# A two-block transformer: the first block's projections, gates and top-k put in another order, modulation columns on TensorE

## The chip, the core and the metric

The kernel runs on one core of a Trainium2 chip. TensorE (PE) does matmuls, VectorE (DVE) and ScalarE (ACT) elementwise work, GpSimd (POOL) and SyncE (SP) mostly issue DMAs here. The metric is the device time of one execution in microseconds (us).

## The reference

Two transformer blocks over 256 tokens of width 1024, all fp32. The first one, to which the change belongs:

```python
mod = silu(c) @ w_ada + b_ada                       # 6 x 1024: shift, scale, gate of mix and of ffn
h = modulate(rmsnorm(x, norm_mix_g), sh_m, sc_m)
q, k, v, qi, ki, wi, u, ga, gb = split(h @ w_in)    # 512 x3, 512, 64, 8, 1024, 1024, 1024 columns
# index scores: per token, 8 heads of 64, one shared key
score = sum_j wi_j * relu(qi_j @ ki.T / 8)          # causal; the 64 largest of a row are kept
y_attn = softmax(q @ k.T / 8 - slope * dist, kept keys) @ v     # 8 heads of 64
z = depthwise_conv31(u_a * sigmoid(u_g)) + b_dw     # 512 channels
y_conv = silu(layernorm(z))
x = x + g_m * ((sigmoid(ga) * (y_attn @ w_attn_proj) + sigmoid(gb) * (y_conv @ w_conv_proj)) @ w_out)
h = modulate(rmsnorm(x, norm_ffn_g), sh_f, sc_f)
x = x + g_f * ((silu(a) * b) @ w_ffn_out),  a, b = split(h @ w_ffn_in)
```

The second block has a like projection (IN2), two attentions (called b and d), a cross attention (CQ, CO), projections (OUT2) and a feed-forward (FFN2).

## The kernel before

**Tiles.** Tokens lie in two tiles t of 128. An fp32 product is made of three products of fp32r halves: activations are kept as a_hi and a_lo, weights as w_hi and w_lo. The unit of work is a *piece*: two k-tiles of 128 by 512 columns, 12 matmuls of 128x512 (lines 456 to 458: hi·hi, lo weights, lo activations). A *slab* of 512 output columns is four pieces; its sums collect in two PSUM banks, one for each t, and two such pairs take turns.

**A piece's path.** SP loads the weights into raw_weights (two pieces a load). ScalarE makes w_hi by a copy (line 915), VectorE w_lo by a subtraction (line 1228), TensorE multiplies. w_hi and w_lo are rings of four: ScalarE's conversion of piece q waits until piece q-4 is used (semaphore piece_used), VectorE's waits for hi_ready, TensorE for lo_ready. When a slab is complete ScalarE evicts its banks (slab_out, one 512-column copy for each t), and the slab after the next waits for that (acc_free).

**Order.** Each engine's program is written out by hand, so that the order in the code is the order on the engine; semaphores tie them together. In the first block TensorE does: the small slab (ki, wi), the slabs u and its gate, q, k, v, qi in loops; then the transposes of qi, ki, q, u (turn4, line 518), 16 index logits (line 599, with a relu on ScalarE, line 1044, and a weighted sum into score on VectorE, line 1425), the transposes of k; gate slab 6; the sums of the mix gate's modulation over partitions (reduce_gate, line 576, and 16 one-column matmuls, line 611); gate slab 7. Meanwhile VectorE finds the 64 largest of each row by eight rounds of MAX8 and MATCH_REPLACE (lines 1455, 1458) with convolution taps between them (line 1442, one tap for 128 channels and 256 tokens an operation). Then come the attention's 16 steps (h, t), tag a1_: scores (line 625), on VectorE bias (1491), scaled and biased scores with their maximum (1478) and its negation (1482), on ScalarE exp (1059), on TensorE transposes of the probabilities (634) and values (641). One of the eight pieces of gate slabs 8 and 9 follows every second step, and six taps every step. Then the conv branch's layernorm (sums by matmuls with mean512, lines 670 and 679, power on POOL, spread 692), the attention projection PA, the conv projection PC, merging with the gates, the transposes of the merged rows (705), the output projection OUT1, and the feed-forward FFN1.

**Modulation.** VectorE makes the rows of w_ada weighted by c (ada_ops, lines 1288 and 1291: one operation for a k-tile of 512 columns, 8 for a slab of 512, 12 slabs), from 1 MB blocks that POOL loads two ahead (line 414). Slabs 0 to 3 are the mix shift and scale, 4 and 5 the mix gate, 6 to 9 the feed-forward's shift and scale, 10 and 11 its gate. For shift and scale the sum over partitions is a run of one-column matmuls (lines 549 and 611) that leaves them as columns.

## Time and profile before

| what | us |
|---|---|
| three executions | 1103.8, 1099.97, 1104.61 (median 1103.8) |
| the profiled execution | 1100.57 |
| its span | 1098.9 |
| busy in it: PE / DVE / ACT / POOL | 952.4 / 658.4 / 475.8 / 27.6 |

The page of the profile gives for each engine the time in which it is busy, the costliest groups of instructions by line, and the DMA issues. A row such as "L1228 DVE ... x277 | 338.3, 1223 | 303.1 <-ACT ..." reads: 277 instructions of line 1228, 338.3 us busy, 1223 ns each, and 303.1 us of idle time ahead of them that mostly ended with ScalarE's w_hi. A table by windows gives the busy time of each engine in a stretch, and the granted clock of TensorE as a share of 2.4 GHz.

### The profile page before, as it was taken

The page shows a single profiled execution, that of the slowest core. Times are in us where ns is not written, and L with a number is a line of the kernel's source. Part 1 is how long each engine was busy: PE and PEld are TensorE (multiplying, and loading weights), DVE is VectorE, ACT ScalarE, POOL GpSimd, SP SyncE. Part 2 cuts the span into 40 slices and gives each one's busy share as a digit, 9 for nine tenths or more (in the row PEclk, how much of TensorE's full clock was granted, in tenths as well). Part 3 has the DMA queues.
Part 4 walks back from the last instruction along what each step waited for, and adds up shares of the span by engine and source line. Part 5 has one row for each costly group of instructions (what it writes and reads, how often), then busy time and mean ns, then how long its engine had stood idle before and what let it go on. Part 6 is the DMA issues. An engine that isn't in the chain of part 4 may idle for free.

```text
span 1098.9 us, 12188 instructions
## 1 busy us (share of the span) xinstructions
PE 952.4 (87%) x4205; PEld 773.1 (70%) x4205; DVE 658.4 (60%) x1074; ACT 475.8 (43%) x704; POOL 27.6 (3%) x40
## 2 busy tenths in 40 slices
PE   1998997958799799999959989866898999999896
PEld 1877885845577688877848866545677778888785
DVE  1975987799765555555764753444754355555443
ACT  3523544234443544443333445544444455555331
POOL 1110110000000000000000000000000000000000
PEclk9995997868898899999979989888999999999998
DMA  9893993321334555554833541222445045555440
GB/s 344 281 328 121 353 361 128 100 78 39 115 115 136 182 184 187 191 191 156 303 115 115 192 153 51 102 77 77 172 133 171 4 154 177 178 183 188 157 150 38
DMA packets 101542, 178.02 MB, mean 162 GB/s; under 512 B 5222, under 2 KB 51419, under 8 KB 101498
## 3 DMA queue, kind: packets, MB, share of 16 engines
q1 hardware_dynamic: 94682, 151.23, 41.2%
q0 software_dynamic: 6816, 26.22, 6.6%
q8 instruction: 26, 0.43, 0.2%
q14 instruction: 18, 0.15, 0.0%
HBM read 176.39 MB, written 1.05 MB: 161 GB/s over the span
## 4 chain that ended last, share of the span: by engine, by line
PE 55%; issue 26%; DVE 12%; ACT 4%; DMA 2%; SPq 0%; POOL 0%; DVEq 0%; POOLq 0%; ACTq 0%
PE bank L456 14%; PE bank L457 13%; PE bank L458 13%; PE bank L753 5%; DVE conv_out L1442 2%; DVE w_lo L1228 2%; ACT w_hi L915 2%; DMA tap_rows<-in_w_dw 1%; PE bank L497 1%; DVE ada_acc L1291 1%; PE bank L599 1%; PE bank L625 1%; PE bank L518 1%; PE bank L866 1%; DMA ada_raw<-in_w_ada 1%
## 5 line engine op out<-in xcount | busy, mean ns | idle before, releaser
L1228 DVE TENSOR_TENSOR w_lo<-raw_weights,w_hi 128x1024 fp32r<-128x1024 f32 x277 | 338.3, 1223 | 303.1 <-ACT w_hi L915 302.3
L915 ACT ACTIVATE w_hi<-raw_weights 128x1024 fp32r<-128x1024 f32 x277 | 293.0, 1060 | 407.7 <-PE bank L458 330.4
L456 PE MATMUL bank<-w_hi,a_hi 128*128 128x512 f32 (+1 forms) x944 | 386.6, 410 | 25.1 <-DVE a_lo L1753 6.0
L457 PE MATMUL bank<-w_lo,a_hi 128*128 128x512 f32 (+1 forms) x944 | 378.3, 401 | 0.0
L458 PE MATMUL bank<-w_hi,a_lo 128*128 128x512 f32 (+1 forms) x944 | 377.9, 400 | 0.0
L456 PEld LDWEIGHTS bank<-w_hi,a_hi 128*128 128x128 f32 x944 | 187.2, 198 | 71.9 <-issue 28.0
L458 PEld LDWEIGHTS bank<-w_hi,a_lo 128*128 128x128 f32 x944 | 185.8, 197 | 39.7
L457 PEld LDWEIGHTS bank<-w_lo,a_hi 128*128 128x128 f32 x944 | 186.9, 198 | 36.6
L1291 DVE SCALAR_TENSOR_TENSOR ada_acc<-ada_raw,row_stats,ada_acc 128x512 f32<-128x512 f32 (+1 forms) x84 | 63.0, 750 | 5.7 <-DMA ada_raw<-in_w_ada 4.0
L753 PE MATMUL bank<-w_hi,ff_hi 128*128 128x512 f32 x176 | 55.4, 397 | 6.3 <-DVE hidden_rows L1615 3.2
L753 PE MATMUL bank<-w_lo,ff_hi 128*128 128x512 f32 x176 | 55.0, 394 | 0.0
L753 PE MATMUL bank<-w_hi,ff_lo 128*128 128x512 f32 x176 | 54.8, 393 | 0.0
L1442 DVE SCALAR_TENSOR_TENSOR conv_out<-conv_in,conv_taps_T,conv_out 128x256 f32<-128x256 f32 x120 | 51.0, 477 | 0.0
L753 PEld LDWEIGHTS bank<-w_hi,ff_hi 128*128 128x128 f32 x176 | 33.0, 189 | 14.2 <-DVE hidden_rows L1615 3.6
L753 PEld LDWEIGHTS bank<-w_hi,ff_lo 128*128 128x128 f32 x176 | 33.6, 191 | 7.2
L753 PEld LDWEIGHTS bank<-w_lo,ff_hi 128*128 128x128 f32 x176 | 33.3, 189 | 7.0
L1067 ACT ACTIVATE probabilities_T<-bank 128x128 f32<-128x128 f32 (+1 forms) x32 | 10.6, 331 | 38.3 <-PE bank L634 38.3
L414 POOL DMA_DIRECT2D ada_raw<-in_w_ada x24 | 18.2, 759 | 301.2 <-DVE ada_acc L1291 292.4
L1059 ACT ACTIVATE probabilities<-masked_scores,row_stats 128x128 f32<-128x128 f32 (+1 forms) x32 | 14.5, 453 | 25.2 <-DVE row_stats L1482 25.2
L1478 DVE CUSTOM_DVE_ANT_0 masked_scores<-bank,bias_tile 128x128 f32<-128x128 f32 (+1 forms) x32 | 11.5, 358 | 23.2 <-issue 11.6
L634 PE MATMUL bank<-constants,probabilities 128*128 128x128 f32 x48 | 12.7, 322 | 14.0 <-ACT probabilities L1059 13.8
L926 ACT ACTIVATE scaled_rows<-x_residual 128x1024 f32<-128x1024 f32 x12 | 12.8, 1081 | 15.7 <-DVE x_residual L1579 15.7
(218 smaller groups left out, 691.1 us busy)
## 6 DMA issues: line engine op xcount, KB each, us to landing
raw_weights<-in_w_in SPq DMA_DIRECT2D x40, 1024.0 KB, 5.2
ada_raw<-in_w_ada POOLq DMA_DIRECT2D x24, 1024.0 KB, 6.3
raw_weights<-in_w_ffn_in SPq DMA_DIRECT2D x44, 512.0 KB, 4.6
raw_weights<-in_w_gate_up SPq DMA_DIRECT2D x44, 512.0 KB, 4.3
raw_weights<-in_w_ffn_out SPq DMA_DIRECT2D x9, 1024.0 KB, 4.9
raw_weights<-in_w_down SPq DMA_DIRECT2D x9, 1024.0 KB, 4.9
raw_weights<-in_w_ckv SPq DMA_DIRECT2D x8, 1024.0 KB, 11.7
raw_weights<-in_w_out SPq DMA_DIRECT2D x8, 1024.0 KB, 4.9
```

The source lines that it names most:

```text
L414: pool.dma_start(ada_raw[:, n % 2, :].rearrange("p (k n) -> p k n", k=4), slab_src(w2["w_ada"], 4 * k, s)).then_inc(ada_landed[n % 2], 16)
L456: pe.matmul(ps, hi[:, kt, ts], wh, start=start, stop=False)
L457: pe.matmul(ps, hi[:, kt, ts], wl, start=False, stop=False)
L458: return pe.matmul(ps, lo[:, kt, ts], wh, start=False, stop=stop)
L634: last = pe.transpose(bank[6][:, kt * P:(kt + 1) * P], p_work[:, n % 2, 0, kt * P:(kt + 1) * P], ident)
L753: last = pe.matmul(bank[2 * t + c][:], lhs[:, kt, ts], w[:, c * W:(c + 1) * W], start=(kt == 0 and n == 0), stop=(kt == KF - 1 and n == 2))
L915: act.activation(w_hi[:, q % RING, 0:m], raw[:, b % RAW, half * PIECE:half * PIECE + m], ACT.Copy)\
L926: act.activation(junk[:, t, :], src[:, t, :], ACT.Square, accum_out=stat[:, t:t + 1])\
L1059: act.activation(p_work[:, n % 2, 0, 0:keys], s_work[:, n % 2, 0, 0:keys], ACT.Exp, bias=stat[:, 34 + n % 2:35 + n % 2], accum_out=stat[:, ...
L1228: dve.tensor_tensor(w_lo[:, q % RING, 0:m], raw[:, b % RAW, half * PIECE:half * PIECE + m], w_hi[:, q % RING, 0:m], ALU.subtract).then_inc ...
L1291: o = dve.scalar_tensor_tensor(out=slot, in0=w, scalar=c, in1=slot, op0=ALU.mult, op1=ALU.add)
L1442: dve.scalar_tensor_tensor(out=conv_out[:, g, :], in0=conv_in[:, g, k:k + SEQ], scalar=taps[:, g, k:k + 1], in1=conv_out[:, g, :], op0=ALU ...
```

## The change

The first block's part up to OUT1 is written anew, and a few things for both blocks:

- Slabs come in the order u, u's gate, qi, q, k, v, then the four gate slabs. The turns, the logits, the index scores, the top-k rounds and the first taps stand between the pieces of slabs 2 to 5.
- All 16 gate pieces go into the attention's steps: one in each of steps 0 to 12, none, one and two in the last three (FILL). VectorE has seven taps in steps 0 to 10 and one in step 11 (A1_TAPS). The gates are evicted as they are, and four large ScalarE operations make their sigmoids after the attention.
- Shift and scale of the feed-forward (slabs 6 to 9 of w_ada, 32 ada_ops of VectorE) become matmuls: ada_columns, line 602 after, is a run of 32 one-column matmuls over two 1 MB blocks of 256 columns (ada_columns_105 and _106 in SBUF), with silu(c) as the column that is multiplied. There are four runs: behind the second piece of slab 3, the first of slab 4, the second of slab 5, and between the first two scores of the attention and its first transposes. POOL loads the eight blocks once their predecessors are used (columns_used).
- The layernorm of the conv branch stands in steps 12 to 15, the conv projection ahead of PA, with tiles of its own for its halves (conv_hi, conv_lo).
- Within a piece the loop over t is now outside, so that tile 0's sums are complete half a piece earlier; a semaphore acc_done lets its eviction, residual or gating start then. This holds for all slabs and projections of both blocks and the feed-forward's end.
- The negation of the maximum is gone in the attentions a1, b (16 steps each) and d (8): scores are scaled by a negative factor and reduced by a minimum, and exp scales by -1.
- SP issues its loads in a straight program in place of two loops; POOL loads 16 blocks for ada_ops and 8 for ada_columns where it loaded 24 for ada_ops.

On TensorE, behind the last slab of the loop, before: the eight transposes of qi, two of ki, 16 of q and u, then the logits (kiT, qiT), eight of k, and the next gate piece.

```order
L518 MATMUL bank<-constants,z_projected 128x128 x8
L585 MATMUL bank<-constants,ki_twice 128x128 x2
L518 MATMUL bank<-constants,z_projected 128x128 x16
L599 MATMUL bank<-kiT,qiT 128x128 x8
L599 MATMUL bank<-kiT,qiT 128x256 x8
L518 MATMUL bank<-constants,z_projected 128x128 x8
L456 MATMUL bank<-w_hi,a_hi 128x512
L457 MATMUL bank<-w_lo,a_hi 128x512
L458 MATMUL bank<-w_hi,a_lo 128x512
```

After, behind slab 3's first piece: qi's turn, then a piece, a column run (L602), three logits, and the next piece.

```order
L538 MATMUL bank<-constants,z_projected 128x128 x8
L474 MATMUL bank<-w_hi,a_hi 128x512
...
L474 MATMUL bank<-w_hi,a_hi 128x512
L475 MATMUL bank<-w_lo,a_hi 128x512
L476 MATMUL bank<-w_hi,a_lo 128x512
L602 MATMUL bank<-row_stats,ada_columns_105 128x1 x16
L602 MATMUL bank<-row_stats,ada_columns_106 128x1 x16
L616 MATMUL bank<-kiT,qiT 128x128 x3
L474 MATMUL bank<-w_hi,a_hi 128x512
L475 MATMUL bank<-w_lo,a_hi 128x512
L476 MATMUL bank<-w_hi,a_lo 128x512
```

The logits and turns that stood in one block of their own now stand in groups behind single pieces, and a run of 32 one-column matmuls has come in between.

On TensorE at the start of the attention, before (L625 scores, L634 transposes of probabilities, L456 to L458 the first gate piece, in step 1):

```order
L625 MATMUL bank<-kT,qT 128x128
L625 MATMUL bank<-kT,qT 128x256
L634 MATMUL bank<-constants,probabilities 128x128
L625 MATMUL bank<-kT,qT 128x128
L634 MATMUL bank<-constants,probabilities 128x128 x2
L625 MATMUL bank<-kT,qT 128x256
L456 MATMUL bank<-w_hi,a_hi 128x512
L457 MATMUL bank<-w_lo,a_hi 128x512
L458 MATMUL bank<-w_hi,a_lo 128x512
```

After (L681 and L690 are the scores and transposes):

```order
L681 MATMUL bank<-kT,qT 128x128
L681 MATMUL bank<-kT,qT 128x256
L602 MATMUL bank<-row_stats,ada_columns_105 128x1 x16
L602 MATMUL bank<-row_stats,ada_columns_106 128x1 x16
L690 MATMUL bank<-constants,probabilities 128x128
L681 MATMUL bank<-kT,qT 128x128
L474 MATMUL bank<-w_hi,a_hi 128x512
L475 MATMUL bank<-w_lo,a_hi 128x512
L476 MATMUL bank<-w_hi,a_lo 128x512
```

The fourth column run stands between the first scores and the first transpose, and the first gate piece already in step 0.

On VectorE, a step of the attention, before (L1491 bias, L1478 scores with their maximum, L1482 negation, L1442 taps):

```order
L1491 SCALAR_TENSOR_TENSOR bias_tile<-constants,score 128x128
L1478 ISA masked_scores,row_stats<-bank,bias_tile 128x128
L1478 ISA row_stats 128x1
L1482 TENSOR_SCALAR row_stats<-row_stats 128x1
L1442 SCALAR_TENSOR_TENSOR conv_out<-conv_in,conv_taps_T,conv_out 128x256 x6
L1491 SCALAR_TENSOR_TENSOR bias_tile<-constants,score 128x256
```

After (L1637 scores with their minimum, L1504 taps, L1626 the bias of the step that follows, L1323 the conversion of a gate piece):

```order
L1637 ISA masked_scores,row_stats<-bank,bias_tile 128x128
L1637 ISA row_stats 128x1
L1504 SCALAR_TENSOR_TENSOR conv_out<-conv_in,conv_taps_T,conv_out 128x256
L1626 SCALAR_TENSOR_TENSOR bias_tile<-constants,score 128x256
L1504 SCALAR_TENSOR_TENSOR conv_out<-conv_in,conv_taps_T,conv_out 128x256 x6
L1323 TENSOR_TENSOR w_lo<-raw_weights,w_hi 128x1024
L1637 ISA masked_scores,row_stats<-bank,bias_tile 128x256
```

The negation is gone, the next step's bias has moved in behind one tap, a tap more and a conversion stand in each step.

The diff, cut to its core:

```diff
+IN1_COLS = (C_U, C_U + W, C_QI, C_Q, C_K, C_V, C_GA, C_GA + W, C_GB, C_GB + W)
...
+FILL = (1,) * 13 + (0, 1, 2)
+A1_TAPS = (7,) * 11 + (1,)
...
+        def ada_column_block(m):
+            if m < 2:
+                pool.wait_ge(nt["lo"], 4 * F_OF[N_H1] + 4)
+            else:
+                pool.wait_ge(sem["columns_used"], m - 1)
+            c0 = 6 * W + m * 2 * P
+            pool.dma_start(ada_cols[m % 2][:], w2["w_ada"].rearrange("(k p) n -> p k n", p=P)[:, :, c0:c0 + 2 * P])\
+                .then_inc(cols_landed[m % 2], 16)
...
-            for kk in range(2):
-                kt = 2 * j + kk
-                for t in range(TT):
-                    last = mm3(bank[2 * (u % 2 if pair is None else pair) + t][:], kbase + kt, t, a_hi, a_lo,
+            for t in range(TT):
+                if j == 0 and u >= 2 and hidden is None:
+                    pe.wait_ge(acc_free[t], (u - (pair is None) if free is None else free) + i * 2)
+                for kk in range(2):
+                    kt = 2 * j + kk
+                    last = mm3(bank[2 * (u % 2 if pair is None else pair) + t][:], kbase + kt, t, hi, lo,
                                wh[:, kk, :], wl[:, kk, :],
                                kt == 0, kt == 2 * n - 1)
+                if t == 0 and j == n - 1 and counted:
+                    last.then_inc(acc_done, 1)
             last.then_inc(piece_used, 1)
...
-        pe.wait_ge(acc_free[0], U_IN1 + 6)
-        pe.wait_ge(acc_free[1], U_IN1 + 6)
-        turn4(4, C_QI, z, sem["t1"])
-        pe.wait_ge(sem["ki_copied"], 1)
-        for t in range(TT):
-            last = pe.transpose(bank[2][:, t * P:(t + 1) * P], ki2[:, t, :, :].rearrange("p a d -> p (a d)"), ident)
-        last.then_inc(sem["t1"], 1)
-        turn4(0, C_Q, z, sem["t1"])
-
-        pe.wait_ge(sem["glu"], TT)
-        turn4(6, C_U, z, sem["conv_turned"])
-
-        pe.wait_ge(sem["t1_copied_act"], 2)
-        pe.wait_ge(sem["t1_copied_dve"], 1)
-        for n, (t, h) in enumerate([(t, h) for t in range(TT) for h in range(HEADS)]):
-            keys = P * (t + 1)
-            if n >= 2:
-                pe.wait_ge(sem["relu_done"], n - 1)
-            half = slice(64 * (h % 2), 64 * (h % 2) + 64)
-            pe.matmul(bank[4 + n % 2][:, 0:keys], qiT[half, h // 2, t * P:(t + 1) * P], kiT[half, 0:keys],
-                      start=True, stop=True).then_inc(sem["logits"], 1)
-        pe.wait_ge(sem["relu_done"], 16)
-        turn4(4, C_K, z, sem["t1"])
...
-        reduce_gate(8 * 10, 0)
-        for j in range(16):
-            last = pe.matmul(bank[4][:, j:j + 1], ada_acc[:, 2 + j // 4, (j % 4) * P:(j % 4 + 1) * P], ones[:, 0:1],
-                             start=True, stop=True)
-        last.then_inc(sem["ada_reduced"], 1)
-        slab(P_IN1 + 28, U_IN1 + 7)
...
+        def ada_columns(s, b):
+
+            for m in (2 * s, 2 * s + 1):
+                pe.wait_ge(cols_landed[m % 2], 16 * (m // 2 + 1))
+                for n in range(2):
+                    c = 2 * (m % 2) + n
+                    for k in range(KD):
+                        last = pe.matmul(bank[b][:, c:c + 1], ada_cols[m % 2][:, k, n * P:(n + 1) * P],
+                                         stat[:, 8 + k:9 + k], start=(k == 0), stop=(k == KD - 1))
+                last.then_inc(sem["columns_used"], 1)
...
+        for s in range(6):
+            for j in range(4):
+                piece(P_IN1 + 4 * s + j, U_IN1 + s, j, 4)
+                if (s, j) == (1, 1):
+                    pe.wait_ge(sem["ki_copied"], 1)
+                    for t in range(TT):
+                        last = pe.transpose(bank[4][:, t * P:(t + 1) * P], ki2[:, t, :, :].rearrange("p a d -> p (a d)"),
+                                            ident)
+                    last.then_inc(sem["ki_turned"], 1)
+                elif (s, j) == (2, 0):
+                    pe.wait_ge(sem["ki_moved"], 1)
+                    reduce_gate(8 * 6, 0, 4).then_inc(sem["ada_reduced"], 1)
+                elif (s, j) == (2, 1):
+                    pe.wait_ge(sem["glu"], TT)
+                    turn4(6, C_U, z, sem["conv_turned"])
+                elif (s, j) == (3, 0):
+                    evicted(2)
+                    pe.wait_ge(sem["gate_copied"], 1)
+                    turn4(4, C_QI, z, sem["qi_turned"])
+                elif (s, j) == (3, 1):
+                    pe.wait_ge(sem["conv_in"], 2)
+                    ada_columns(0, 6)
+                    pe.wait_ge(sem["qi_moved"], 2)
+                    logits(0, 3)
+                elif (s, j) == (3, 2):
+                    logits(3, 6)
+                elif (s, j) == (3, 3):
+                    logits(6, 8)
+                elif (s, j) == (4, 0):
+                    logits(8, 10)
+                    ada_columns(1, 7)
+                    logits(10, 11)
+                elif (s, j) == (4, 1):
+                    logits(11, 13)
+                    evicted(3)
+                    pe.wait_ge(sem["mod_copied"], 3)
+                    turn4(6, C_Q, z, sem["q_turned"])
+                    logits(13, 14)
+                elif (s, j) == (4, 2):
+                    logits(14, 16)
+                elif (s, j) == (5, 0):
+                    evicted(4)
+                    pe.wait_ge(sem["q_moved"], 2)
+                    turn4(6, C_K, z, sem["k_turned"])
+                elif (s, j) == (5, 1):
+                    pe.wait_ge(sem["relu_done"], 16)
+                    ada_columns(2, 4)
...
+            if first is not None:
+                first()
             for n in range(len(STEPS)):
                 turn_p(n)
                 if n + 2 < len(STEPS):
                     scores(n + 2)
-                if between is not None and n % 2:
-                    between(n // 2)
+                if between is not None:
+                    between(n)
...
+        def gate_pieces(n):
+
+            for j in range(filled(n), filled(n + 1)):
+                piece(P_IN1 + 24 + j, U_IN1 + 6 + j // 4, j % 4, 4, pair=1)
+            if n == 12:
+                pe.wait_ge(sem["conv_done"], 4 * TAPS)
+                pe.wait_ge(sem["mod_copied"], 5)
+                for g in range(CG):
+                    last = pe.matmul(bank[7][:, 0:SEQ], mean512, conv_out[:, g, :], start=(g == 0), stop=(g == CG - 1))
+                last.then_inc(sem["ln_mean"], 1)
+            elif n == 13:
+                pe.wait_ge(sem["ln_square"], 1)
+                for t in range(TT):
+                    for g in range(CG):
+                        last = pe.matmul(bank[7][:, t:t + 1], conv_sq[:, g, t * P:(t + 1) * P], mean512[:, 0:1],
+                                         start=(g == 0), stop=(g == CG - 1))
+                last.then_inc(sem["ln_sumsq"], 1)
+            elif n == 14:
+                pe.wait_ge(sem["ln_diagonal"], 1)
+                pe.matmul(bank[7][:, 0:SEQ], ones, conv_sq[:, 0, :], start=True, stop=True).then_inc(sem["ln_spread"], 1)
+
+        def last_modulation():
+
+            pe.wait_ge(sem["k_moved"], 2)
+            ada_columns(3, 7)
+
+        evicted(5)
+        pe.wait_ge(sem["mod_copied"], 4)
+        pe.wait_ge(sem["k_moved"], 2)
+        attention("a1_", qT, kT, C_V, 0, gate_pieces, last_modulation)
...
-            act.wait_ge(piece_used, p + 1 + i * 8)
             for t in range(TT):
+                if t == 0:
+                    act.wait_ge(acc_done, u + 1 + i * 2)
+                else:
+                    act.wait_ge(piece_used, p + 1 + i * 8)
...
-                dve.tensor_tensor_reduce(s_work[:, n % 2, 0, 0:keys], bank[4 + n % 2][:, 0:keys], bias, DH ** -0.5,
-                                         -3e38, ALU.add, ALU.max, stat[:, 32 + n % 2:33 + n % 2])\
+                dve.tensor_tensor_reduce(s_work[:, n % 2, 0, 0:keys], bank[4 + n % 2][:, 0:keys], bias, -DH ** -0.5,
+                                         3e38, ALU.add, ALU.min, stat[:, 32 + n % 2:33 + n % 2])\
                     .then_inc(event(tag, "max"), 1)
-                dve.wait_ge(*after(tag, "max", n + 1))
-                dve.tensor_scalar(stat[:, 34 + n % 2:35 + n % 2], stat[:, 32 + n % 2:33 + n % 2], -1.0, None, ALU.mult)\
-                    .then_inc(event(tag, "negmax"), 1)
                 if between is not None:
...
+        for n, (h, t) in enumerate(STEPS):
+            keys = P * (t + 1)
+            dve.wait_ge(*after("a1_", "scores", n + 1))
             dve.wait_ge(*after("a1_", "bias", n + 1))
-            return bias_t[:, 0:keys]
-
-        second_modulation()
-
-        def taps_and_weights(n):
-            conv_taps(6)
-            if n >= 5 and n % 2:
-                conv(P_IN1 + 36 + (n - 5) // 2)
-
-        dve.wait_ge(sem["top_step"], step)
-        softmax_steps("a1_", selected_bias, taps_and_weights)
-        conv(P_IN1 + 42, 2)
-        assert taps_done[0] == CG * TAPS
+            if n >= 2:
+                dve.wait_ge(*after("a1_", "exp", n - 1))
+            dve.tensor_tensor_reduce(s_work[:, n % 2, 0, 0:keys], bank[4 + n % 2][:, 0:keys], bias_t[:, 0:keys],
+                                     -DH ** -0.5, 3e38, ALU.add, ALU.min, stat[:, 32 + n % 2:33 + n % 2])\
+                .then_inc(event("a1_", "max"), 1)
+            here = A1_TAPS[n] if n < len(A1_TAPS) else 0
+            conv_taps(min(here, 1))
+            if n + 1 < len(STEPS):
+                selected_bias(n + 1)
+            conv_taps(max(here - 1, 0))
+            if n:
+                conv(P_IN1 + 28 + filled(n - 1), FILL[n - 1])
```

## Rows read from the trace of the kernel before

**Rows 1.** Page: costliest groups (busy us, mean ns, idle before), DMA issues (KB, us).

```profile
L1228 DVE TENSOR_TENSOR w_lo<-raw_weights,w_hi 128x1024 fp32r<-128x1024 f32 x277 | 338.3, 1223 | 303.1 <-ACT w_hi L915 302.3
L915 ACT ACTIVATE w_hi<-raw_weights 128x1024 fp32r<-128x1024 f32 x277 | 293.0, 1060 | 407.7 <-PE bank L458 330.4
...
ada_raw<-in_w_ada POOLq DMA_DIRECT2D x24, 1024.0 KB, 6.3
```

**Rows 2.** Windows: start:end length, busy PE PEld DVE ACT POOL, clock, DMA, GB/s.

```profile
124.40:167.60 43.20, 43.18 (x191) 35.43 (x189) 37.59 (x46) 21.97 (x25) 5.26 (x7) 1.00 1.01 366
167.60:190.00 22.40, 16.71 (x67) 12.46 (x68) 15.28 (x33) 10.01 (x24) 0.00 (x0) 0.69 0.33 108
190.00:221.90 31.90, 31.90 (x132) 25.59 (x131) 25.66 (x75) 8.41 (x9) 0.00 (x0) 0.84 0.27 87
221.90:230.60 8.70, 0.04 (x1) 0.07 (x1) 8.63 (x24) 3.32 (x4) 0.00 (x0) 0.62 0.43 135
230.60:290.80 60.20, 49.44 (x201) 36.15 (x202) 57.02 (x164) 24.33 (x60) 0.00 (x0) 0.83 0.16 56
290.80:302.40 11.60, 7.09 (x35) 6.16 (x35) 6.87 (x11) 5.32 (x7) 0.71 (x1) 0.71 0.43 154
302.40:326.20 23.80, 23.80 (x100) 19.50 (x99) 15.06 (x17) 10.48 (x12) 0.00 (x0) 0.93 0.35 111
326.20:333.00 6.80, 2.55 (x18) 2.31 (x15) 5.78 (x8) 2.54 (x4) 0.00 (x0) 0.77 0.68 217
sum 208.60, PE 174.72 PEld 137.66 DVE 171.88 ACT 86.38 POOL 5.97; mean PE 21.84 PEld 17.21 DVE 21.49 ACT 10.80 POOL 0.75
```

**Rows 3.** Timeline of TensorE (start, duration): two matmuls at each clock level.

```profile
101.30 0.63 PE L456 MATMUL bank<-w_hi,a_hi 128*128 128x512 f32 x1
101.72 0.63 PE L457 MATMUL bank<-w_lo,a_hi 128*128 128x512 f32 x1
...
104.86 0.39 PE L456 MATMUL bank<-w_hi,a_hi 128*128 128x512 f32 x1
105.09 0.39 PE L457 MATMUL bank<-w_lo,a_hi 128*128 128x512 f32 x1
```

**Rows 4.** Groups of TensorE by line, 99.87 to 333 us: logits, turns, gate sums.

```profile
L599 PE MATMUL bank<-kiT,qiT 64*128 64x128 f32 (+1 forms) x32 | 10.0, 528 | 0.9 <-ACT relu_tile L1044 0.9
...
L518 PE MATMUL bank<-constants,z_projected 128*128 128x128 f32 x40 | 7.4, 353 | 4.2 <-ACT z_projected L1002 2.2 <-DVE z_projected L1519 1.6 <-ACT relu_tile L1044 0.5
...
L576 PE MATMUL bank<-ada_acc,constants 128*128 128x512 f32 x4 | 1.9, 591 | 0.0
```

**Rows 5.** One-column matmuls of lines 611 and 679: count, min/median/max ns, first and last start.

```profile
L611 PE MATMUL bank<-constants,ada_acc x12: 250/250/250, 204.8 to 206.0; 128*128 128x1 f32 x12
...
L679 PE MATMUL bank<-constants,conv_sq x16: 352/352/373, 296.6 to 299.8; 128*128 128x1 f32 x16
```

**Rows 6.** Windows around line 611: during the run, at its end, behind it.

```profile
204.06:206.90 2.84, 2.84 (x28) 2.84 (x26) 2.84 (x11) 0.57 (x2) 0.00 (x0) 1.00 0.31 121
207.00:208.10 1.10, 1.10 (x7) 1.10 (x7) 1.03 (x3) 0.00 (x0) 0.00 (x0) 0.50 0.00 0
208.10:213.70 5.60, 5.60 (x14) 4.44 (x15) 3.11 (x10) 0.03 (x1) 0.00 (x0) 0.50 0.85 289
```

**Rows 7.** Windows: two attention steps without a gate piece.

```profile
247.39:250.05 2.66, 2.45 (x15) 1.57 (x13) 2.59 (x9) 1.27 (x4) 0.00 (x0) 1.00 0.00 0
```

**Rows 8.** Timeline of VectorE: taps, then a step of 256 keys, the conversion behind it.

```profile
244.92 2.45 DVE L1442 SCALAR_TENSOR_TENSOR conv_out<-conv_in,conv_taps_T,conv_out 128x256 f32<-128x256 f32 x6
247.29 0.42 DVE L1491 SCALAR_TENSOR_TENSOR bias_tile<-constants,score 128x256 f32<-128x256 f32 x1
...
250.65 1.22 DVE L1228 TENSOR_TENSOR w_lo<-raw_weights,w_hi 128x1024 fp32r<-128x1024 f32 x1
```

**Rows 9.** Timeline of VectorE: negation in d, residuals at FFN2's end.

```profile
723.49 0.17 DVE L1727 TENSOR_SCALAR component_stats<-component_stats 128x2 f32<-128x2 f32 x1
...
1088.48 2.48 DVE L1579 TENSOR_TENSOR x_residual<-bank,x_residual 128x512 f32<-128x512 f32 x4 [8.56 <-PE bank L753]
```

522 lines of the change are left out of this document (296 added, 226 removed).

## The prediction

> **What bounds the kernel now.** I read first the busiest lines of the page, then a table of windows over the stretch that the change rebuilds, then single instructions inside it. On the page the pieces' two conversions are long lines, w_lo on VectorE with 1223 ns each and w_hi on ScalarE with 1060 ns, but both idle mostly for the engine ahead of them [rows 1]. So TensorE sets the pace, except where VectorE has other work. The table by stage shows where that is [rows 2]. It covers 124.4 to 333.0 us, that is slabs u to qi, the logits and index scores, the gate slabs 6 and 7 with top-k, the entry of the attention, the attention, the conv branch's normalization with PA's wait, PA and PC, and the merge up to OUT1's first matmul. Slabs and projections hold TensorE busy throughout (43.18 of 43.20, 31.90 of 31.90, 23.80 of 23.80). It idles 5.7 us among the logits, 8.7 at the entry, 10.8 in the attention, 4.5 in the normalization and 4.3 in the merge: 174.72 of 208.60 busy. At the entry VectorE is busy 8.63 of 8.70 with the last modulation columns, and in the attention 57.02 of 60.20. These two the change wants to empty. The granted clock is the third reading: its mean is 0.62 to 0.84 in six of the eight stages, and a matmul of 128x512 starts every 0.427 us at half clock (1.2 GHz) and every 0.227 us at full (2.4 GHz) [rows 3]. A piece of 12 is 2.72 us at full.
>
> **The change part by part.** I add up the same stretch of the new kernel along TensorE's order up to the attention. VectorE's whole work of the first four stages is 37.59 + 15.28 + 25.66 + 8.63 = 87.2 us [rows 2], less the 24 us of (c) 63, and now stands beside 24 pieces, their small work and three column runs, by (a) to (c) 65 + 14 + 39 = 118 us of TensorE.
>
> (a) 40 pieces at full clock: 40 x 2.72 = 108.8. That is 24 in slabs 0 to 5 and 16 in the attention, in place of 32 ahead of it and 8 in it.
>
> (b) Small work between the pieces: four turns of 8 transposes (40 in 7.4 us busy), 16 logits (10.0 busy, with records that overlap), two gate sums (1.9 for two pairs before), the turn of ki [rows 4]. I take 5.9 + 7 + 1.7 + 0.5 = 15. The waits of before among them (5.7) are gone if ScalarE copies during the next piece; the price with that cover gone is again 5.7, for the range.
>
> (c) The modulation columns. Removed: 32 VectorE operations of some 750 ns, 24 us, of which 8.6 stood open at the entry [rows 2]. Added: four runs of 32 one-column matmuls on TensorE, each between two pieces, thus on the path. fp32 matmuls leave two records each: 16 of them stand as 32 records at L611. At full clock such records start 0.11 us apart (12 in 204.8 to 206.0), at half 0.21 (16 in 296.6 to 299.8) [rows 5]. A run of 64 is thus 7.0 us at full and 13.4 at half. Which one: L611 begins at 204.06 behind a slab. To 206.90 the clock is 1.00, with TensorE busy 2.84 of 2.84; from 207.00 it is 0.50, though TensorE is still busy all the time (1.10 of 1.10), and the dense matmuls behind it stay at 0.50 until 213.70: 14 starts in 5.60 us, where full clock takes 14 x 0.227 = 3.2, so 2.4 are lost [rows 6]. By this I take for each run 2.9 us at full (27 records) and 37 x 0.21 = 7.8 at half, 10.7, and 2.4 in the piece behind it: 4 x 13.1 = 52.4. Bounds: 4 x 7.0 = 28.0 if the clock holds, 4 x (13.4 + 2.4) = 63.2 if a run starts at half. I take the value of L611, the same form of operation in the same place between dense pieces.
> The Trainium skill, "TensorE: Matmul & The Clock Gate", section "LDWEIGHTS (loading the stationary operand)", gives a weight load as its columns over 1.2, in ns, so 107 ns for 128 columns, with no word on the clock. The trace agrees at full clock (0.11) and differs at half (0.21); by the page alone the runs would be about 27 us and the total near 1093 with full-clock pieces, an estimate from that page.
>
> (d) Entry of the attention. The 8.63 us of VectorE are gone. Left: the last piece's conversion wait and two evictions, taken as twice the 1.06 of a conversion [rows 1], 2.2; the two score matmuls, 1.2; a first step without a piece's cover, 1. Sum 4.4 (bounds: the scores alone, 1.2, and the 8.7 of before). The last run of (c) stands here too, and hides the first softmax.
>
> (e) Attention. A step's own matmuls: two steps without a piece took 2.66 us [rows 7], so 16 x 1.33 = 21.3. A VectorE step of 256 keys was 3.36 us before (starts 247.29 and 250.65), six taps take 2.37 of a step (244.92 to 247.29) [rows 8]; with 128 keys it is shorter, so 3.2 in the mean. The removed negation saves 0.17, by the same operation elsewhere [rows 9]; added are a seventh tap, 0.39, and w_lo in nearly every step, 1.2: about 4.6. TensorE's step is 2.72 + 1.33 = 4.05, so VectorE sets nine of the steps that have seven taps, 9 x 0.55 = 5. Three evictions, which the next gate slab waits for in the same banks, add half a conversion each, 1.4. Sum 6.4 beside (a).
>
> (f) Normalization of the conv branch: its operations are the same, now inside steps 12 to 15 and with the conv projection ahead of PA. I leave the 11.60 of before and add 2.4, a piece at half behind the one-column sums: 14. If the steps hide the waits it is 9.5.
>
> (g) Merge to OUT1: 6.80 [rows 2] plus the turn of y1, now between the projections, 1.5: 8.3. Deferred sigmoids lie on ScalarE beside PA and PC and cost nothing as long as those pieces last.
>
> Sum: 108.8 + 15 + 52.4 + 4.4 + 21.3 + 6.4 + 14 + 8.3 = 230.6, against 208.6: +22.0.
>
> (h) Elsewhere. The negation removed in d: 8 x 0.17 = 1.4; in b 16 of them, mostly beside pieces, 0.6. The half-slab signal lets tile 0's eviction start half a piece (1.36) earlier: at the end of the second feed-forward the four residuals take 2.48 us [rows 9], of which two now lie beside matmuls, 1.2; at three output projections 0.4 each, 1.2. FFN1's end gains nothing, its gate rows stand in front. Sum -4.4 (-1 to -6). The straight SP loop has the same loads. POOL's eight 1 MB column loads take the place of 8 slab loads of the same size; such a load lands in 6.3 us [rows 1], and three or more pieces of 2.72 stand between a block's release and its next run, so I cost blocks 0 to 5 at nothing; with that cover gone each run would wait one load.
>
> Net +17.6 on the profiled execution's 1100.6 (span 1098.9 and 1.7 around it), 1118. The three times shown are 1100.0 to 1104.6, median 1103.8, so by that median the forecast is +14, or 1.3%.
>
> **The rivals.** First, not slower: the clock holds at 2.4 GHz through the runs, since TensorE is never idle there. Then a run is 7.0 (-14.8 in all), no piece behind runs at half (-9.6), and the 2.4 of (f) and some of its sums go too (-4): 28.4 less, 1089.7. It decides when some 60% of the 28 us at half is absent. For it: most dense stretches sit at 1.00. Against it: L611 is just this case, and fell while busy. The Trainium skill, the same page, section "Part 1: The HAM clock gate", says that the gate is set by how busy the engine has been and that idleness throttles it; by that rule this rival holds. The trace disagrees at L611 (busy 1.10 of 1.10 at 0.50).
>
> Second, no change: the clock falls in two of the four runs alone, since a run's surroundings differ (the first and third stand among pieces, the second among logits, the last behind a wait). Each run that keeps it saves 10.7 - 7.0 = 3.7 and the 2.4 behind it: 1118 - 12 = 1106. If (f) gives back its 4.5 as well it is 1101.5. For it speaks that stretches of the trace with like work differ in clock (0.84 and 0.93 in two dense stages) [rows 2], against it that nothing tells the runs of the change from L611.
>
> Third, slower still: POOL issues column block 7 only once the third run is through with block 5, and before the last run stand just two pieces and the entry, some 11 us. A load of 6.3 fits there alone; beside the gate slabs' loads it may not, and then the last run, and ScalarE's and VectorE's first steps behind it, wait up to one load more: 1124. If the runs begin at half as well (63.2 in place of 52.4), it is 1129, with both 1135.
>
> That the change does not do what it says is excluded: the order of the instructions shows the runs, logits and turns between the pieces.
>
> **How the numbers follow.** Forecast 1118 (1108 to 1123): 0.45. Slower still, 1123 to 1135: 0.17. No change, 1097 to 1108: 0.16. Clock held, 1088 to 1097: 0.22. A measurement of this kernel tells about 0.5% (5.5 us) from no change. So slower by over that 0.62, within it 0.16, faster 0.22. The range takes in 1092 (the middle of the first rival) to 1134 and leaves out about 2 in 10; the likeliest case's own range is 1108 to 1123.
>
> **What would show it.** L602's four runs last 10.7 us each, with the granted clock 1.00 and then 0.50 in each, and the next piece's matmuls start 0.43 us apart. Slab 5 ends some 97 us after slab 0's start at 124, so near 221, the first attention score stands near 223 and OUT1's first matmul near 354 (before: 333). A VectorE step in the attention is 4.6. Runs of 7 us with clock 1.00 would prove the forecast wrong toward 1090; an L602 that waits for its load, or a wait in front of logits on ScalarE's conversions, wrong toward 1125.

## The result and the profile after

The changed kernel takes 1110.0 us (median of 9 executions), the kernel before 1103.2 (9 executions): the ratio is 1.0071, with a 95% interval of 1.0050 to 1.0092. It is slower by about 8 us, by just more than the half per cent that can be told from no change. The forecast was slower, 1118, with a range of 1092 to 1134: the direction and the main cost held, and the size was some 8 us too large: +14 us against the old median was forecast, and the change costs about half of that.

First the head of the page and the one new line among the costly groups (columns as in [rows 1]):

```profile
span 1107.7 us, 12368 instructions
...
PE 983.3 (89%) x4429; PEld 804.6 (73%) x4429; DVE 628.5 (57%) x1002; ACT 481.4 (43%) x716; POOL 28.7 (3%) x40
...
L602 PE MATMUL bank<-row_stats,ada_columns 128*128 128x1 f32 x256 | 43.4, 306 | 0.0
```

VectorE is busy 29.9 us less than before, TensorE 30.9 us more. The column runs are 43.4 us of TensorE; its other work took 12.5 us less of busy time. The table by stage of the changed kernel, columns as in [rows 2]: slabs 2 to 5 with logits, runs and top-k; the wait at the entry; scores and the last run; steps 0 to 12; step 13 and the piece of step 14; the end of the attention and the first conv pieces; the rest of the projections; the merge up to OUT1.

```profile
124.40:217.40 93.00, 91.68 (x454) 76.56 (x452) 55.34 (x129) 30.09 (x49) 5.30 (x6) 0.83 0.55 187
217.40:219.60 2.20, 0.00 (x0) 0.01 (x1) 2.17 (x8) 2.10 (x4) 0.00 (x0) 1.00 0.00 0
219.60:234.00 14.40, 14.38 (x69) 14.07 (x69) 10.12 (x29) 1.71 (x3) 0.00 (x0) 0.54 0.22 73
234.00:290.90 56.90, 54.27 (x235) 40.92 (x235) 45.45 (x112) 24.82 (x56) 0.00 (x0) 0.97 0.31 105
290.90:307.10 16.20, 11.76 (x50) 10.00 (x49) 5.34 (x12) 3.15 (x9) 0.71 (x1) 0.68 0.20 66
307.10:321.10 14.00, 13.56 (x71) 11.32 (x69) 7.46 (x9) 11.74 (x16) 0.00 (x0) 1.00 0.27 78
321.10:339.60 18.50, 16.98 (x76) 13.64 (x75) 13.76 (x17) 10.20 (x12) 0.00 (x0) 1.00 0.58 200
339.60:346.40 6.80, 2.55 (x17) 2.31 (x15) 5.74 (x8) 2.59 (x4) 0.00 (x0) 0.79 0.66 215
sum 222.00, PE 205.19 PEld 168.84 DVE 145.36 ACT 86.40 POOL 6.01; mean PE 25.65 PEld 21.10 DVE 18.17 ACT 10.80 POOL 0.75
```

The stretch begins at the same 124.4 us in both kernels and holds the same 40 pieces; it took 208.6 [rows 2] and takes 222.0, 13.4 more. The spans differ by 8.8, so 4.6 us were won elsewhere. TensorE idles 16.8 us in the stretch in place of 33.9: the idle time that the change went after is mostly gone, 8.7 to 2.2 at the entry and 10.8 in the attention's 16 steps to 2.6 in the first 13 of them (steps 13 to 15 now hold the layernorm's wait of 4.4). What was bought with it costs more. Windows around the runs (same columns) show how: the first run until the clock falls, its rest, the piece behind it, the piece behind the third run, and the run at the attention's start.

```profile
144.41:149.00 4.59, 4.59 (x43) 4.59 (x42) 4.14 (x9) 1.06 (x1) 0.66 (x1) 1.00 0.29 84
149.10:153.80 4.70, 4.70 (x25) 4.68 (x24) 0.00 (x0) 0.00 (x0) 0.12 (x1) 0.50 1.01 368
155.70:160.20 4.50, 4.50 (x13) 3.35 (x12) 1.16 (x4) 0.28 (x1) 0.00 (x0) 0.60 0.67 231
...
209.80:213.50 3.70, 3.70 (x10) 2.93 (x10) 0.16 (x1) 0.00 (x0) 0.88 (x1) 0.50 0.78 263
...
220.70:233.90 13.20, 13.20 (x65) 13.20 (x64) 9.02 (x28) 0.61 (x3) 0.00 (x0) 0.50 0.24 79
```

The reader should see three things. TensorE is busy without a gap in all of them. The clock is 1.00 at the start of a run behind a dense piece and falls within it, as at L611 [rows 6]: 4.6, 3.9 and 3.9 us after the start of the first three runs, and it does not come back before their end, so that the piece behind pays too. The run at the entry, which starts at 220.4 after 2.2 us of waiting, is at half clock from 220.7 to its end.

The longest waits of TensorE in the stretch (instruction that waited, what ended the wait: total us, times, longest):

```profile
PE bank L730 <- DVE conv_sq L1657: 4.4, 1, 4.4
PE bank L771 <- DVE z_projected L1722: 4.2, 1, 4.2
PE bank L690 <- ACT probabilities L1144: 2.5, 5, 0.6
PE bank L681 <- ACT z_projected L1073: 2.2, 1, 2.2
PE bank L474 <- DVE z_projected L1709: 1.5, 1, 1.5
PE bank L616 <- ACT relu_tile L1100: 1.3, 2, 0.9
```

### The profile page after: what moved, and what is told of

Same layout as the page of the kernel before. It is cut to its first block, busy times and chain, and to the rows that moved or that the text cites. A ratio compares the mean times of both kernels' runs of the same rounds, so it can differ in the third digit from the quotient of the medians.

```text
span 1107.7 us, 12368 instructions
## 1 busy us (share of the span) xinstructions
PE 983.3 (89%) x4429; PEld 804.6 (73%) x4429; DVE 628.5 (57%) x1002; ACT 481.4 (43%) x716; POOL 28.7 (3%) x40
## 4 chain that ended last, share of the span: by engine, by line
PE 56%; issue 26%; DVE 11%; ACT 4%; DMA 2%; SPq 0%; POOL 0%; DVEq 0%; POOLq 0%; ACTq 0%
PE bank L474 13%; PE bank L475 13%; PE bank L476 13%; PE bank L819 5%; PE bank L602 4%; DVE w_lo L1323 3%; DVE conv_out L1504 2%; ACT w_hi L983 2%; DMA tap_rows<-in_w_dw 1%; DVE ada_acc L1386 1%; PE bank L517 1%; PE bank L681 1%; DMA ada_raw<-in_w_ada 1%; PE bank L538 1%; PE bank L616 1%
## 5 line engine op out<-in xcount | busy, mean ns | idle before, releaser
L1323 DVE TENSOR_TENSOR w_lo<-raw_weights,w_hi 128x1024 fp32r<-128x1024 f32 x277 | 338.2, 1223 | 341.2 <-ACT w_hi L983 340.0
L475 PE MATMUL bank<-w_lo,a_hi 128*128 128x512 f32 (+1 forms) x928 | 373.3, 402 | 0.0
L476 PE MATMUL bank<-w_hi,a_lo 128*128 128x512 f32 (+1 forms) x928 | 373.2, 402 | 0.0
L474 PEld LDWEIGHTS bank<-w_hi,a_hi 128*128 128x128 f32 x928 | 184.9, 199 | 73.2 <-issue 22.9
L476 PEld LDWEIGHTS bank<-w_hi,a_lo 128*128 128x128 f32 x928 | 183.5, 198 | 39.8
L475 PEld LDWEIGHTS bank<-w_lo,a_hi 128*128 128x128 f32 x928 | 184.3, 199 | 36.1 <-issue 0.2
L1504 DVE SCALAR_TENSOR_TENSOR conv_out<-conv_in,conv_taps_T,conv_out 128x256 f32<-128x256 f32 x120 | 51.9, 483 | 0.0
L602 PEld LDWEIGHTS bank<-row_stats,ada_columns 128*128 128x128 f32 x256 | 43.4, 269 | 0.8 <-issue 0.7
L1386 DVE SCALAR_TENSOR_TENSOR ada_acc<-ada_raw,row_stats,ada_acc 128x512 f32<-128x512 f32 (+1 forms) x56 | 42.0, 749 | 3.6 <-DMA ada_raw<-in_w_ada 2.4
L602 PE MATMUL bank<-row_stats,ada_columns 128*128 128x1 f32 x256 | 43.4, 306 | 0.0
L424 POOL DMA_DIRECT2D ada_raw<-in_w_ada x16 | 12.2, 763 | 263.5 <-DVE ada_acc L1386 254.8
L994 ACT ACTIVATE scaled_rows<-x_residual 128x1024 f32<-128x1024 f32 x12 | 12.8, 1082 | 14.2 <-DVE x_residual L1741 14.2
```

Source lines behind the costliest of these rows:

```text
L424: pool.dma_start(ada_raw[:, n % 2, :].rearrange("p (k n) -> p k n", k=4), slab_src(w2["w_ada"], 4 * k, s)).then_inc(ada_landed[n % 2], 16)
L474: pe.matmul(ps, hi[:, kt, ts], wh, start=start, stop=False)
L475: pe.matmul(ps, hi[:, kt, ts], wl, start=False, stop=False)
L476: return pe.matmul(ps, lo[:, kt, ts], wh, start=False, stop=stop)
L602: last = pe.matmul(bank[b][:, c:c + 1], ada_cols[m % 2][:, k, n * P:(n + 1) * P], stat[:, 8 + k:9 + k], start=(k == 0), stop=(k == KD - 1))
L994: act.activation(junk[:, t, :], src[:, t, :], ACT.Square, accum_out=stat[:, t:t + 1])\
```

## The experiments

The theory under test: the loss is the column runs, first by their length on TensorE's path and second by the clock that they bring down, for themselves and the piece behind. Two rivals: VectorE sets the pace in slabs 2 to 5, so that taking the runs out returns little; and the clock falls there for another reason than the form of these matmuls. Each time stands beside executions of the kernel before on the same chip; ratios are to those.

### Most of the runs left out

```diff
-                    for k in range(KD):
+                    for k in range(1):
-                                         stat[:, 8 + k:9 + k], start=(k == 0), stop=(k == KD - 1))
+                                         stat[:, 8 + k:9 + k], start=(k == 0), stop=True)
```

> The changed kernel with one k-tile of eight in each column run (4 one-column matmuls, 8 records, in place of 32), so the feed-forward's shift and scale are summed over an eighth of the rows; loads and waits as they were. Theory: the runs stand on TensorE's path with their 43.4 us (four runs of 9.4, 10.3, 10.1 and 13.5) and some 7 us in the pieces behind them at half clock. About 4 us of runs are left, so 46 us are to be had, less what VectorE then holds up (its work in slabs 2 to 5 is about as long as TensorE's without the runs): 1070, between 1063 and 1077. Rival: TensorE is not the limit there and VectorE's top-k, taps and conversions fill the time: 1085 to 1100.

Measured: 1074.1 us, ratio 0.9768 (0.9736 to 0.9799), against the 1.0071 of the changed kernel 3.0% or 33 us less. 39 us of runs went (four of about 1 us are left) and some 7 behind them, and 13 of the 46 came back. Three waits are new or longer: 5.3 us in the first row are the first softmax, which the last run had covered, and 1.7 and 1.6 stand ahead of a piece and of q's turn (same columns of waits):

```profile
PE bank L690 <- ACT probabilities L1144: 7.9, 6, 5.3
...
PE bank L474 <- issue: 1.7, 1, 1.7
PE bank L538 <- DVE modulation_T L1477: 1.6, 1, 1.6
```

The theory's range (1063 to 1077) holds it, the rival's does not. With an eighth of the modulation columns the rest of the change is worth about 2.3%; that is a price and not a kernel, since the columns have to be made somewhere.

### The row form

The same products with the operands exchanged: the stationary operand is one column, 256 columns move.

```diff
-                    for k in range(KD):
-                        last = pe.matmul(bank[b][:, c:c + 1], ada_cols[m % 2][:, k, n * P:(n + 1) * P],
-                                         stat[:, 8 + k:9 + k], start=(k == 0), stop=(k == KD - 1))
+                for k in range(KD):
+                    last = pe.matmul(bank[b][0:1, c:c + 2 * P], stat[:, 8 + k:9 + k], ada_cols[m % 2][:, k, :],
+                                     start=(k == 0), stop=(k == KD - 1))
...
+            for c in range(4):
+                last = pe.transpose(bank[b][:, c:c + 1], mod_row[0:1, c * P:(c + 1) * P], ident[0:1, 0:1])
```

> The changed kernel with the operands of the column matmuls exchanged: silu(c)'s column is the stationary operand and 256 columns of w_ada move past it, 16 matmuls of 128x256 a run; the row that comes out is copied by VectorE and turned into columns by four transposes a piece later. Theory (the clock falls because of the one-column matmuls): a run takes 16 x 0.43 = 6.9 us at full clock and nothing behind it runs at half, plus some 1.5 us a run for copy and turns: 43.4 - 33 = 10 from the runs and 7 behind, 1093 (1088 to 1098). Rival (the clock falls here for another reason, the waits around the logits or a stretch's power, whatever form stands there): a run stays near 13 us at half, 1108 to 1118.

Measured: 1100.4 us, ratio 0.9988 (0.9969 to 1.0006), 0.8% or 9 us below the changed kernel: half of the gain that was expected. Windows of the first run, the piece behind it, and the two parts of the run at the entry:

```profile
143.20:150.10 6.90, 6.90 (x32) 2.53 (x32) 3.99 (x8) 1.06 (x1) 0.88 (x1) 1.00 0.55 182
151.40:154.30 2.90, 2.90 (x13) 2.17 (x12) 1.50 (x4) 0.28 (x1) 0.00 (x0) 1.00 1.04 356
...
215.10:220.70 5.60, 5.60 (x17) 1.79 (x17) 2.58 (x7) 0.00 (x1) 0.00 (x0) 0.62 0.04 14
220.80:224.10 3.30, 3.30 (x16) 1.18 (x14) 0.00 (x0) 0.00 (x0) 0.00 (x0) 1.00 0.00 0
```

In the row form a run is 6.9 us at 1.00 and the piece behind it is at 1.00 too, in the same place where the one-column run fell to 0.50 and its piece had 0.60. This settles the second rival: the form of the matmuls brings the clock down, not the place. Which part of the form does it, the single moving column or the 128 columns loaded for each, no run separates. The run at the entry starts at half, behind a wait, and is back at full clock within itself, which the one-column run there never was. The gain that is missing is mostly in two waits for the copies of the rows (2.2 of the 5.2 were there before, as evictions), in 6.8 us at half clock right behind the second of them (the window below), and in the 2 us that the run at the entry loses by starting at half:

```profile
PE bank L692 <- DVE modulation_T L1497: 5.2, 1, 5.2
...
PE bank L539 <- DVE modulation_T L1497: 2.6, 1, 2.6
```

```profile
178.40:185.20 6.80, 6.80 (x17) 4.54 (x18) 1.82 (x7) 1.21 (x4) 0.00 (x0) 0.50 0.32 123
```

### The runs in chunks

```diff
+        def ada_chunk(q, b):
+            m, n = q // 2, q % 2
...
+            for k in range(KD):
+                last = pe.matmul(bank[b][:, c:c + 1], ada_cols[m % 2][:, k, n * P:(n + 1) * P],
...
                     logits(3, 6)
+                    ada_chunk(3, 6)
```

> The changed kernel with the same 128 one-column matmuls, but in 16 chunks of 8 behind 14 single pieces (two behind the last of slab 3 and the first of slab 4) instead of four runs of 32. Theory: the clock falls in a long run, so chunks of 16 records run at full clock, 1.75 us each, 28 us in all, and no piece behind them at half: 1110 - 15 - 7 = 1088 (1083 to 1094); chunks in the attention may cost less still where TensorE waits for VectorE. Rival (the clock falls with any group of one-column matmuls): a chunk takes 2.5 to 3.4 us and a piece behind each loses 1 to 2 us: 1115 to 1140.

Measured: 1101.8 us, ratio 1.0025 (1.0003 to 1.0048), 0.5% or 5 us below the changed kernel, a quarter of what was expected. Windows of a chunk, of the piece behind two chunks in a row, and of the attention's first two pieces:

```profile
137.33:139.03 1.70, 1.70 (x17) 1.70 (x16) 0.35 (x1) 1.44 (x3) 0.00 (x0) 1.00 0.39 152
...
163.87:168.10 4.23, 4.23 (x16) 2.89 (x15) 0.84 (x3) 0.00 (x0) 0.88 (x1) 0.67 0.99 362
...
215.00:220.10 5.10, 5.10 (x13) 4.01 (x13) 4.71 (x14) 0.61 (x2) 0.00 (x0) 0.52 0.00 0
222.79:226.70 3.91, 3.91 (x11) 3.12 (x11) 3.07 (x8) 1.31 (x3) 0.00 (x0) 0.57 0.02 4
```

In slabs 2 to 5 a single chunk of 8 matmuls (16 records) is 1.8 us at 1.00 with a full-clock piece behind it. Where two stand in a row the piece behind is at 0.67. At the entry nothing covered the first softmax any more, TensorE had waited 3.2 us, and the first pieces there were near half clock; behind the single chunks of these steps, which ran at 1.00 themselves, the clock fell again. So the expectation was right for single chunks in slabs 2 to 5 alone, and left out the doubles, the entry and the first steps.

### The columns on VectorE again

The direct undoing of this part, all else as changed: 32 operations of 128x512, spread over slabs 2 to 5.

```diff
+DVE_MOD = (0, 2, 2, 2, 2, 2, 2, 2, 2, 2, 2, 2, 4, 4, 2, 0)
...
                 conv(P_IN1 + 4 * s + 4 + k)
+                mod_ops(DVE_MOD[4 * (s - 2) + k])
```

> The changed kernel with the feed-forward's shift and scale made by VectorE again (32 operations of 128x512, spread over slabs 2 to 5, from the same 1 MB loads in the same place) and 16 one-column matmuls before the attention as in the kernel before; all else as changed. Theory: TensorE loses 43 us of runs and 7 behind, 4 us of column sums come back; VectorE gains 24 us of work where it has little slack without the runs (slabs 2 to 5: about 60 us of 58), so some 24 us are given back: 1088 (1082 to 1095), faster than the kernel before. Rival (VectorE is the limit in slabs 2 to 5 in the changed kernel already): 1105 to 1115.

Measured: 1094.7 us, ratio 0.9944 (0.9927 to 0.9962): 1.3% less than the changed kernel and 0.6% less than the kernel before, at the upper end of the theory's range (1082 to 1095). The part that was moved to TensorE is thus the part that makes the change a loss. TensorE now waits for VectorE, at the column sums and at the logits:

```profile
PE bank L601 <- DVE ada_acc L1482: 14.8, 1, 14.8
PE bank L615 <- ACT relu_tile L1088: 7.4, 6, 3.2
```

### The columns on GpSimd

```diff
+        pool.wait_ge(sem["ada_reduced"], 2)
...
+                pool.tensor_scalar(w, w, c, None, ALU.mult).then_inc(sem["mod_scaled"], 1)
...
+                o = pool.tensor_tensor(slot, slot, w, ALU.add)
```

> The changed kernel with the feed-forward's shift and scale made by GpSimd, which stands idle there: 32 multiplications and 28 additions of 128x512 in the place of the column runs, the loads as they were, 16 one-column matmuls before the attention. Theory: as with most of the runs left out (1074), plus 4 us of column sums: 1072 to 1080, as long as an operation of GpSimd takes under 1.5 us, since 60 of them have the 92 us of slabs 2 to 5. No row shows such an operation on GpSimd; at 2.5 us the attention waits 60 us for it and the time is 1130 to 1140. Rival: GpSimd and VectorE disturb each other at the memory, so that taps and conversions take longer: a tap over 0.45 us in place of 0.40 and 1085 to 1100 even with short operations.

Measured: 1129.5 us, ratio 1.0249 (1.0224 to 1.0274). GpSimd's groups and its issues of the column loads (columns as in [rows 1]):

```profile
L461 POOL TENSOR_SCALAR ada_columns<-ada_columns,row_stats 128x512 f32<-128x512 f32 x28 | 47.3, 1688 | 0.1
L464 POOL TENSOR_TENSOR ada_acc<-ada_acc,ada_columns 128x512 f32<-128x512 f32 x28 | 44.1, 1573 | 2.3
...
L432 POOL DMA_DIRECT2D ada_columns<-in_w_ada x8 | 6.3, 793 | 15.1 <-PE bank L609 13.3 <-POOL ada_acc L464 1.8
```

At 1.6 to 1.7 us an operation the 60 take 98 us, and TensorE waits for the last. The theory's condition (under 1.5 us) failed, and the rival's slower taps came as well. A third part is this kernel's order: its loads were not "as they were", for GpSimd waited 13.3 us for the mix gate's sums before it issued the first one, and its first operation starts at 136.85, 12 us into the stretch. The wait of TensorE, and VectorE's taps from 124.4 to 260 us in this kernel:

```profile
PE bank L618 <- POOL ada_acc L464: 43.6, 1, 43.6
...
L1508 DVE SCALAR_TENSOR_TENSOR conv_out<-conv_in,conv_taps_T,conv_out 128x256 f32<-128x256 f32 x58 | 40.3, 726 | 0.0
```

and the taps of the changed kernel in the same stretch:

```profile
L1504 DVE SCALAR_TENSOR_TENSOR conv_out<-conv_in,conv_taps_T,conv_out 128x256 f32<-128x256 f32 x86 | 37.5, 479 | 0.0
```

VectorE's own multiply and add for the modulation, from the page of the changed kernel:

```profile
L1386 DVE SCALAR_TENSOR_TENSOR ada_acc<-ada_raw,row_stats,ada_acc 128x512 f32<-128x512 f32 (+1 forms) x56 | 42.0, 749 | 3.6 <-DMA ada_raw<-in_w_ada 2.4
```

### A piece in the layernorm's wait

```diff
-FILL = (1,) * 13 + (0, 1, 2)
+FILL = (1,) * 16
```

> The changed kernel with one gate piece in each of the 16 attention steps (FILL of sixteen ones) in place of none in step 13, one in 14 and two in 15. In the changed kernel TensorE waits 4.44 us in step 13 for VectorE's squares, with nothing in between. Theory: a piece of 2.7 us stands in that wait now, and what the last step loses as cover is ScalarE and VectorE work that lies beside the next projection: 2 to 3 us less than the changed kernel's 1110, so 1107.5. Rival: the two pieces at the end covered the attention's outputs and the swish, and the wait moves there: 1109 to 1111.

Measured: 1110.0 us, ratio 1.0066 (1.0043 to 1.0088): the same as the changed kernel. The rival held. The wait for the squares went from 4.4 to 1.5 us, and 2.7 us came back in front of the first conv piece, where there had been 0.4:

```profile
PE bank L474 <- DVE conv_lo L1671: 3.1, 1, 3.1
...
PE bank L730 <- DVE conv_sq L1657: 1.5, 1, 1.5
```

### The negation put back

```diff
+            dve.tensor_scalar(stat[:, 34 + n % 2:35 + n % 2], stat[:, 32 + n % 2:33 + n % 2], 1.0, None, ALU.mult)\
+                .then_inc(event("a1_", "negmax"), 1)
```

> The changed kernel with an operation of the negation's size put back behind each minimum in the attentions a1, b and d (40 times a multiplication of 128x1 or 128x2 by 1, which the exponential waits for). Theory: in d 8 x 0.17 = 1.4 us, in b about 0.6, and in a1, where VectorE sets the pace, 16 x 0.15 = 2.4: 4.4 us more, 1114.4. Rival: the operation is hidden beside TensorE's pieces everywhere: within 1 us of 1110.

Measured: 1111.7 us, ratio 1.0095 (1.0071 to 1.0119), beside 1.0071 for the changed kernel. The intervals overlap; the difference of 2.6 us by ratios lies between the two expectations and is not settled by the times. The traces show where it can lie: TensorE's waits for the probabilities in a1 grow from 2.5 us in five steps to 4.6 in ten, while the part with b and d, from FFN1's first residual to OUT2's, takes 244.4 us in place of 244.1. So by one profile of each the negation costs some 2 us of waits in a1 and 0.3 in b and d, where the theory had 2.4 and 2.0.

```profile
PE bank L690 <- ACT probabilities L1144: 4.6, 10, 0.9
```

### Tile 0's early signal not used

```diff
-            return (piece_used, pieces) if t else (acc_done, u + 1)
+            return (piece_used, pieces)
```

(and the same in slab_out and the evictions of CKV, IN2 and CQ)

> The changed kernel with tile 0's evictions, gatings and residuals waiting for the whole last piece of a slab again (the loop over tiles stays as it is, the early signal is not used). Theory: 1.2 us at FFN2's end, 0.4 at each of three output projections, 0.5 at each of three evictions of the attention's gate slabs and 0.5 at the attention's entry: 4 us more, 1114. Rival: evictions lie beside other work but for FFN2's end: 1.2 us more, 1111.

Measured: 1113.0 us, ratio 1.0114 (1.0089 to 1.0140), 0.4% above the changed kernel, with intervals that just overlap: 3 us by the medians and 4.7 by the ratios, nearer to the theory's 4 than to the rival's 1.2, but not settled by the times. At FFN2's end the residuals (timeline of VectorE, in brackets the idle time ahead) waited 8.56 us for TensorE here and 7.20 in the changed kernel, the 1.36 of half a piece. From the end of TensorE's last matmul to the end of the program it is 10.4 us here and 9.2 in the changed kernel, so that 1.2 us are gained there, as the theory had it:

```profile
1100.32 2.48 DVE L1741 TENSOR_TENSOR x_residual<-bank,x_residual 128x512 f32<-128x512 f32 x4 [8.56 <-PE bank L819]
```

```profile
1097.11 2.65 DVE L1741 TENSOR_TENSOR x_residual<-bank,x_residual 128x512 f32<-128x512 f32 x4 [7.20 <-PE bank L819]
```

### The row form with its copies earlier

```diff
                     logits(6, 8)
+                    ada_columns(1, 7)
...
                     logits(8, 10)
-                    ada_columns(1, 7)
+                    turn_row(1, 7)
                     logits(10, 11)
...
+                elif (s, j) == (4, 3):
+                    pe.wait_ge(sem["relu_done"], 16)
+                    ada_columns(2, 4)
```

> The row form for all four slabs as in the earlier run of it (1100.4), with the second and third run two pieces and two pieces earlier and their copies ahead of what waited for them (2.65 us in front of q's turn and 5.15 us, of which 2.2 were evictions, in front of the first score). Theory: 2.65 and 2.9 us of waits go, 1095 (1092 to 1098). Rival: the waits had stood for VectorE being late altogether (its top-k), and come back in front of the first score: 1099 to 1102.

Measured: 1093.3 us, ratio 0.9928 (0.9901 to 0.9956), in the theory's range. (The second run stands one piece earlier, not two: behind the last piece of slab 3 in place of the first of slab 4.) The wait in front of q's turn is gone with the 6.8 us at half clock behind it; of the 5.2 in front of the first score 4.3 are left. So the gain came from the first wait (2.6) and the clock behind it (at half speed 6.8 us lose about 3.4, an estimate) and only 0.9 from the second, not as it had been added up.

### Half on VectorE, half in the row form

```diff
+DVE_MOD = (0, 3, 3, 2, 2, 2, 2, 2) + (0,) * 8
...
+                elif (s, j) == (4, 3):
+                    pe.wait_ge(sem["relu_done"], 16)
+                    ada_columns(2, 4)
```

> The changed kernel with the feed-forward's shift (two slabs of w_ada) made by VectorE in slabs 2 and 3, where it has slack, 16 operations, and its scale by TensorE in the row form, 16 matmuls of 128x256 for each slab, one run behind the last piece of slab 4 and one at the attention's start. Theory: the two engines are near balance there: without runs the first score came at 187.9 us in the run with few columns; TensorE gets one row run and sums (7.0 + 1.8) ahead of the entry and VectorE 12 us beside logits that had waits; at the entry the second run covers the first softmax. First score at 203, OUT1 some 12 us before the 347 of the changed kernel, 1088 (1083 to 1093): faster than the kernel before by 1%. Rival: VectorE sets the pace in slabs 2 to 5 whatever is taken from TensorE: not below the 1094.7 of the form with all on VectorE.

Measured: 1088.6 us, ratio 0.9887 (0.9860 to 0.9914); the first score starts at 202.95. The theory held. Two waits of TensorE were left over:

```profile
PE bank L639 <- ACT relu_tile L1124: 6.2, 4, 4.0
...
PE bank L703 <- DVE modulation_T L1508: 3.9, 1, 3.9
```

### The same with two of VectorE's orders changed

```diff
+                if (s, k) == (3, 1):
+                    index_scores(0, 3)
...
                 mod_ops(DVE_MOD[4 * (s - 2) + k])
...
+                    modulation_columns(2, 4)
                     top_rounds(1, range(5, 7), 1)
-                    modulation_columns(2, 4)
```

> The mixed form (shift on VectorE, scale in TensorE's row form) with two changes of VectorE's order: in the three pieces of slab 3 that have logits the index scores come ahead of the modulation operations and taps, and the third slab's columns are copied ahead of the last but one top-k rounds. In the mixed run TensorE waited 4.04 us at 149 for relu, which waited 7.44 for a score behind taps and modulation, and a piece behind it ran at half clock; at 199 it waited 3.91 us for the copy and the row run behind it took 9.4 in place of 7.0. Theory: some 4 + 1.5 us at the logits and 2 + 2 at the entry go: 1081 to 1085 in place of 1088.6. Rival: VectorE's own work sets the end of slab 5 (top-k), so that a wait taken from TensorE ahead comes back behind: 1086 to 1089.

Measured: 1083.5 us, ratio 0.9842 (0.9817 to 0.9867): 1.6% faster than the kernel before and 2.3% than the changed one, in the theory's range. Against the form ahead of it (0.9887) the intervals just overlap. The waits, and windows of the piece behind slab 3's first logits, of slabs 4 and 5, and over the entry with its run:

```profile
PE bank L639 <- ACT relu_tile L1124: 3.4, 4, 1.0
...
PE bank L703 <- ACT z_projected L1097: 2.2, 1, 2.2
```

```profile
152.30:159.10 6.80, 6.70 (x18) 4.80 (x18) 6.52 (x14) 0.89 (x4) 0.89 (x1) 0.50 0.86 298
...
160.00:200.00 40.00, 37.47 (x178) 25.06 (x176) 34.05 (x93) 15.40 (x27) 2.65 (x3) 1.00 0.57 185
200.00:215.00 15.00, 14.36 (x64) 8.00 (x65) 14.12 (x40) 4.54 (x10) 0.00 (x0) 1.00 0.22 71
```

From 160 on the clock is 1.00 and both engines are busy 34 to 37 of 40 us in slabs 4 and 5: this is where the work was to be balanced. The terms were not all met: at the entry the wait is 2.2 and the run 7.0 us as expected, but at the logits 2.8 us of waiting went in place of 4, and the piece behind them is still at half clock.

## Why the prediction was right, and where it was off

**The runs (c): right, and the largest term.** Forecast were 42.8 us of runs and 9.6 behind them. They measure 43.4, as 9.4, 10.3, 10.1 and 13.5 (the same runs are 41.6, 43.2 and 41.9 in the three experiments that leave them alone), and about 7.4 behind: the pieces take 4.7, 4.3, 7.7 (two) and 4.3 where 2.72 each is full clock. Taking the rates and the fall of the clock from L611, an operation of the same form between dense pieces, was what made the sum right. That it came out to within 1 us is partly luck: in the first three runs the clock fell 4.6, 3.9 and 3.9 us after the start and not 2.9, which made them 2.3 us shorter together, and in the fourth after 0.3 us, which made it 2.8 longer; the prediction had a run that begins at half among its bounds and in the third rival. The Trainium skill, "TensorE: Matmul & The Clock Gate", section "Part 1: The HAM clock gate", says that the gate is set by how busy the engine has been. By that rule the first rival would have held (1090); the trace disagrees in all four runs, which were busy 100% while the clock fell or stayed low.

**The entry (d): right in its parts.** 2.2 us of waiting (2.2), 0.9 of scores (1.2), and the first softmax covered by the run: with few matmuls left in the run, 5.3 us of it came to light.

**Elsewhere (h): the sum came out, its terms only in part.** -4.4 was forecast and -4.6 came, by one profile of each kernel. FFN2's end is shown, with the 1.2 that were forecast. The negation in b and d is not: 2.0 were forecast, and putting it back costs 0.3 there. The largest part, 2.8 us, came where the forecast had little, in the cross attention from OUT2's residual to CO's: 77.3 us before and 74.5 after. With the early signal unused this part takes 74.9, so 0.4 are the signal's. The rest goes with the clock: the kernel before has 6.8 us at half clock in it and the changed one none (windows of these 6.8 us before, and of the whole part after). FFN1 went the other way, by 1.1. So the agreement of the sums is in good part luck.

```profile
848.60:855.40 6.80, 5.93 (x21) 4.70 (x20) 1.96 (x4) 3.05 (x5) 0.00 (x0) 0.50 0.47 149
```

```profile
820.30:894.80 74.50, 66.51 (x321) 54.28 (x321) 37.91 (x59) 35.25 (x61) 0.70 (x1) 1.00 0.34 113
```

**The stretch's other terms: 8.6 us too large, which is the miss.** By the stages of the table above, with the forecast's terms put into the same bounds: slabs 2 to 5 97.8 forecast, 93.0 measured; entry and last run 14.1, 16.6; steps 0 to 12 62.4, 56.9; layernorm steps 19.4, 16.2; their end 13.7, 14.0; the other pieces 16.3, 18.5; merge 6.8, 6.8. The terms that were mis-sized:

- Steps 0 to 12, by 5.5. Of these 0.8 are the piece behind the last run (c) and 1.0 the first step's chain of (d), which the run covered. The rest is (e): 6.4 were forecast, and TensorE idles 2.6 us in these steps (56.90 less 54.27), at five waits for ScalarE's probabilities. VectorE does set the pace in the middle ones, but with 4.45 us a step (two steps from 246.87 to 255.77) and not 4.6, and no wait for an eviction shows.
- (c) and (b) in slabs 2 to 5 by 4.8: 2.3 for three runs, 1.4 for the pieces behind them, 1.1 for the small work.
- (f) by 3.2. The wait of 4.4 for the squares stayed, but other work of the steps lay beside the rest. Putting a piece into that wait does not help; the end of the chain then waits instead.
- (g) the other way, by 2.2. "Cost nothing as long as those pieces last" failed: ScalarE's four sigmoids (about 1 us each) stand ahead of y1's conversion and PA's weights, VectorE waits 4.1 us for that conversion, and TensorE 1.5 us in front of PA's first piece for VectorE's gating of the conv slab.

**A slip in the prediction.** It calls the first stage of the stretch "slabs u to qi" and counts 24 pieces in slabs 0 to 5. At 124.4 both kernels have done u and its gate; the first stage is q, k, v and qi, and the 40 pieces after the change are 16 in slabs 2 to 5, 16 in the attention and 8 in PC and PA. The number of pieces and so the sum are the same by chance, as the eight pieces of u and its gate that it counted stand for the eight of PC and PA that it left out. But VectorE's 63 us stand beside some 97 us of TensorE, not 118, and slab 5's end was to be counted from slab 2's start. VectorE was busy 55.3 of 93.0 there, so the conclusion that TensorE sets the pace held.

**The rivals and the range.** The clock held (0.22): it fell, as above. No change (0.16): it wanted two of the four runs at full clock, and none was; but what it said of (f), 4.5 us less, came by 3.2. Slower still (0.17): the last run did not wait for its load, the wait ahead of it was for ScalarE's evictions; of the runs that begin at half, which it feared for all four, one came. The range of 1092 to 1134 takes in the old time and a gain of 1%, so that it was met says little; the likeliest case's own, 1108 to 1123, was met at its lower end.

## What to carry to other kernels

Moving work off a busy engine is a price at the place where it lands: 24 us of VectorE became 51 us of TensorE here, and the best move tried was to keep half of it on VectorE, where it had slack, and to give the other half to TensorE in another form. In these runs a matrix by a vector on TensorE was better with the vector as the stationary operand and the matrix moving; as one-column matmuls the same products took 1.4 to 2 times as long, and the dense work behind them paid as well. When a wait is filled, ask what waits next: a piece put into a 4.4 us wait gave nothing back, and the last 5 us of the best form came from the order of a few short operations on VectorE.

## What the runs showed of the hardware

- One-column fp32 matmuls in a row let the granted clock fall from 1.00 to 0.50 with TensorE busy all the time; 32 of them took 9.4 to 13.5 us. The same products with 256 moving columns took 6.9 us at 1.00. Eight one-column matmuls between full pieces in slabs 2 to 5 kept 1.00 (1.8 us); in the attention's first steps, between transposes, scores and pieces, they ran at 1.00 and the piece behind was at 0.57.
- After a wait the row form came from a mean of 0.62 in its first 5.6 us to 1.00 within one run; the one-column run in the same place was at 0.50 for 13.2 us, to its end (TensorE had waited 5.2 and 2.2 us).
- GpSimd took 1.57 to 1.69 us for an elementwise operation of 128x512 on fp32, where VectorE's took 0.75 for a multiply and add; while it worked, VectorE's taps of 128x256 took 726 ns in place of 479.
